# The experts' stage of a two-block model on float32r halves, with weights split on three engines

## The chip, the core and the metric

The kernel runs on one core of a Trainium2 chip. A core has five engines that run their own queues of instructions and wait for each other through semaphores: TensorE (PE, matrix products), VectorE (DVE), ScalarE (ACT), GpSimd (POOL) and SyncE (SP, which here only issues transfers). Sixteen DMA engines move data between the memory of the chip (HBM) and the core's on-chip memory (SBUF). Products go to PSUM, which PE writes and DVE and ACT read. The metric is the device time of one execution in microseconds (us).

## What is computed

Two model blocks one after the other over 2048 tokens of width 1024: a Fourier branch beside grouped-query attention, then latent attention beside an mLSTM, and then a mixture of experts. The part that matters here is the last one: each token goes to 2 of 32 experts; the 4096 pairs, sorted by expert, are cut into blocks of 128 rows, each block of one expert, padded where an expert's rows don't fill it.

```python
P = M + N_EXPERTS * MOE_BLK          # 4096 + 32 * 128 rows
nb = P // MOE_BLK
...
def expert(args):
    xb, e = args                     # 128 x 1024 rows, one expert
    return (jax.nn.silu(xb @ w_g[e]) * (xb @ w_u[e])) @ w_d[e]   # 1024 x 256, 1024 x 256, 256 x 1024

y = lax.map(expert, (x_rows, block_e)).reshape(P, D)
out = jnp.zeros((T + 1, D)).at[row_tok].add(y * row_w[:, None])[:T]
```

All inputs and the output are float32.

## The kernel before

The program is a sequence of stages, each with its own tiles, whose names carry a letter: A (projections), B (Fourier), C (attention), O (output product, twice), D, M, F (second block), T (routing), X (experts), Z (final). The stages don't overlap. T computes which rows and which weights each block takes, and writes the lists `rowtok` and `widx`; X is `stage_experts`, and Z gathers what X has written to `y`.

X works through `NBLK` = 64 blocks, and all of it is written by hand: each engine has its own loop, and its order is the order of the code. For block n:

- POOL (`load`, L2938 to L2947) computes two columns of indices and issues four indirect transfers: 128 rows of x, and the gate, up and down weights of the block's expert, 1 MB each, into one of `NB` = 4 buffers. It waits until the down product of block n - 4 is done (`y_done`).
- PE transposes the rows (`turn`, eight transposes into `psT`, L2980). ACT and DVE copy one half of that each to `xT` (L3043, L3082). PE then multiplies in float32: eight products for gate and eight for up, of 256 columns (`gate_up`, L2991, into one of two `psG`).
- ACT computes the sigmoid as exp, ln(1 + ...) and exp (L3048 to L3050), DVE multiplies twice (`gated`, L3086, L3087), which gives `a`. PE transposes it (`turn_a`, L2999), DVE copies that to `aT` (L3091).
- PE multiplies with the down weights, eight products of 512 columns (`down`, L3009, into `psY`). ACT and DVE copy a half each to `y` (L3055, L3096), and SP stores it.

PE's loop runs, in this order: the transposes of a(n), gate and up of block n + 1, the transposes of x(n + 2), the down product of block n. So ACT and DVE have their work on block n + 1 while PE does the down product of block n.

The stages O and Z already multiply in another way, which the change brings here: each float32 operand is split into a high half, rounded to the type float32r, and a low half, the difference, in the same type; three products (high by high, high by low, low by high) are added up in PSUM:

```python
nc.tensor.matmul(psH[k][:, cols], mh[:, k, kd], wh[:, kd, cols], start=(kd == 0), stop=False)
nc.tensor.matmul(psH[k][:, cols], mh[:, k, kd], wl[:, kd, cols], start=False, stop=False)
mm = nc.tensor.matmul(psH[k][:, cols], ml[:, k, kd], wh[:, kd, cols], start=False, stop=(kd == KD - 1))
```

There ACT makes the high half (a cast, L1203 for weights), DVE the low half (a subtraction, L1278). In stage F POOL does such subtractions too (L2121, L2122), while DVE does others (L2293).

Of the kernel before, what the change touches and what calls it, by code (L numbers as in the profile page):

```python
# [25 lines left out]
P = 128  # L26
# [25 lines left out]
NBLK = 2 * S // P + NE  # L52
# [2823 lines left out]
def stage_experts(nc, d):  # L2876

    KE = DE // P
    NB = 4
    with ExitStack() as stack:  # L2880
# [3 lines left out]
        none = st.sb("none", [P, 2], I32)  # L2884
        wi = st.sb("wi", [P, NBLK], I32)
        ix = st.sb("ix", [P, NB, 2], I32)
        x = st.sb("x", [P, NB, D])
        wg = st.sb("wg", [P, NB, KD * DE])
        wu = st.sb("wu", [P, NB, KD * DE])
        wd = st.sb("wd", [P, NB, KE * D])  # L2890
        xT = st.sb("xT", [P, 2, KD, P])
# [3 lines left out]
        aT = st.sb("aT", [P, KE, P])  # L2895
# [12 lines left out]
        xT_a = st.sem("xT_a")  # L2908
        xT_v = st.sem("xT_v")
# [15 lines left out]
        }  # L2925
        with nc.Block() as block:

            @block.gpsimd
            def _(pool):
# [4 lines left out]
                def load(n, k, free):  # L2934

                    if free:
                        pool.wait_ge(y_done, n - (NB - 1))
                    nc.gpsimd.tensor_tensor(ix[:, k, 0:1], rt[:, bass.ds(n, 1)], none[:, 0:1], ALU.add)  # L2938
                    nc.gpsimd.tensor_tensor(ix[:, k, 1:2], wi[:, bass.ds(n, 1)], none[:, 0:1], ALU.add).then_inc(ix_ready, 1)
                    pool.wait_ge(ix_ready, n + 1)  # L2940
                    nc.gpsimd.tensor_tensor(none[:, 1:2], none[:, 0:1], none[:, 0:1], ALU.add)
                    rows = bass.IndirectOffsetOnAxis(ix[:, k, 0:1], 0)
                    weights = bass.IndirectOffsetOnAxis(ix[:, k, 1:2], 0)
                    pool.indirect_dma_start(x[:, k], None, d["hf"], rows).then_inc(x_loaded[k], 16)
                    pool.indirect_dma_start(wg[:, k], None, views["wg"], weights).then_inc(gu_loaded[k], 16)
                    pool.indirect_dma_start(wu[:, k], None, views["wu"], weights).then_inc(gu_loaded[k], 16)
                    pool.indirect_dma_start(wd[:, k], None, views["wd"], weights).then_inc(wd_loaded[k], 16)  # L2947

                for k in range(NB):
                    load(k, k, False)  # L2950
                with pool.Fori(1, NBLK // NB) as i:
                    for k in range(NB):
                        load(NB * i + k, k, True)

            @block.sync
            def _(sp):
                sp.dma_start(ident[:], d["ident"]).then_inc(c_loaded, 16)
                sp.dma_start(rt[:], d["rowtok"]).then_inc(c_loaded, 16)
                sp.dma_start(wi[:], d["widx"]).then_inc(c_loaded, 16)
# [541 lines left out]
```

## Time and profile before

| | |
|---|---|
| median of 3 runs | 5127.49 us (5126.95 to 5136.96) |
| profiled execution, its own time | 5126.62 us |
| its span | 5125.1 us |
| granted clock of PE, mean | 0.876 |
| PE busy | 4248.8 us (83%) |
| DVE busy | 2614.6 us (51%) |
| ACT busy | 1788.0 us (35%) |
| POOL busy | 971.4 us (19%) |
| X: gate products, 1024 of 128x256 | 233.5 us |
| X: up products, 1024 of 128x256 | 231.5 us |
| X: down products, 512 of 128x512 | 230.4 us |

How to read it: shares of busy time are means over stages with different limits. X is only the stretch from about 4030 to 4784 us, so what the change is worth has to be read there, from the order of time and from the busy times of that stretch, and not from the shares of the whole. Matrix products overlap in the pipeline, so the time of one is taken from the distance of two starts and not from its recorded duration. A clock of 1.00 is 2.4 GHz, 0.50 is 1.2 GHz.

### The profile page before, as it was taken

How to read it: one execution, taken by the hardware profiler on the slowest of the kernel's cores; microseconds unless marked ns; L12 is line 12 of the kernel's file. 1: busy time of each engine (PE TensorE's matmuls, PEld its weight loads, DVE VectorE, ACT ScalarE, POOL GpSimd, SP SyncE). 2: the span in 40 equal slices, each digit the busy share in tenths (PEclk: the TensorE clock that was granted, in tenths of full speed). 3: DMA queues.
4: the chain of work that ended last, by engine and by line, in shares of the span. 5: the costliest groups of instructions: out<-in, count | busy, mean ns of one | idle time of the engine just before them, and what ended most of it. 6: DMA issues, size and time to landing. Idle time of an engine off the chain costs nothing. (4 is left out here: it accounts for less than half of the span.)

```text
span 5125.1 us, 58779 instructions
## 1 busy us (share of the span) xinstructions
PE 4248.8 (83%) x19007; PEld 3072.8 (60%) x19029; DVE 2614.6 (51%) x3983; ACT 1788.0 (35%) x3704; POOL 971.4 (19%) x984
## 2 busy tenths in 40 slices
PE   6999885999997959976552989889787499999588
PEld 5887342666665848853001666667567377777466
DVE  4565897666664320023894688786325122222255
ACT  2221000888885222233100555555221011121355
POOL 0000300000000200000001455563000433333110
PEclk9999897999998979988555799888895799999799
DMA  3211502011112521124303223221441599999432
GB/s 119 66 57 54 146 20 49 17 25 25 25 25 103 171 102 59 65 80 113 76 12 71 60 56 78 66 51 40 159 149 65 210 366 362 367 367 367 168 125 91
DMA packets 246343, 592.59 MB, mean 116 GB/s; under 512 B 65347, under 2 KB 126857, under 8 KB 217277
## 3 DMA queue, kind: packets, MB, share of 16 engines
q1 hardware_dynamic: 194665, 312.95, 19.1%
q0 software_dynamic: 51552, 278.03, 15.3%
q8 instruction: 71, 1.16, 0.1%
q14 instruction: 55, 0.45, 0.0%
HBM read 463.95 MB, written 132.19 MB: 116 GB/s over the span
## 5 line engine op out<-in xcount | busy, mean ns | idle before, releaser
L1012 DVE TENSOR_TENSOR C_el<-C_e,C_eh 128x512 fp32r<-128x512 f32 (+1 forms) x544 | 373.3, 691 | 256.3 <-ACT C_eh L1044 254.5
L1043 ACT ACTIVATE C_e<-C_psS 128x512 f32<-128x512 f32 (+1 forms) x544 | 326.7, 601 | 152.1 <-PE C_psS L1064 120.9
L1044 ACT ACTIVATE C_eh<-C_psS 128x512 fp32r<-128x512 f32 (+1 forms) x544 | 322.9, 594 | 0.0
L656 DVE TENSOR_REDUCE B_mx<-B_ps 128x1 f32<-128x1024 f32 x256 | 296.5, 1216 | 21.6 <-PE B_ps L746 20.6
L2293 DVE TENSOR_TENSOR F_el<-F_e,F_eh 128x512 fp32r<-128x512 f32 x192 | 262.3, 1375 | 75.9 <-ACT F_eh L2426 74.3
L3082 DVE COPY X_xT<-X_psT 128x512 f32<-128x512 f32 x64 | 44.2, 691 | 487.8 <-PE X_psT L2980 487.8
L846 PE MATMUL M_ps<-M_kb,M_qb 96*128 96x512 bf16 (+2 forms) x320 | 147.3, 555 | 148.9 <-DVE M_mx L872 78.7
L337 PE MATMUL A_psG<-A_wh,A_uh 128*128 128x512 f32 (+1 forms) x656 | 252.0, 384 | 22.4 <-DVE A_late L447 8.0
L1063 PE MATMUL C_psS<-C_qs,C_kh 128*128 128x512 f32 (+1 forms) x544 | 221.0, 406 | 47.7 <-DVE C_qs L991 40.8
L338 PE MATMUL A_psG<-A_wl,A_uh 128*128 128x512 f32 (+1 forms) x656 | 249.2, 380 | 0.0
L339 PE MATMUL A_psG<-A_wh,A_ul 128*128 128x512 f32 (+1 forms) x656 | 248.7, 379 | 0.0
L2991 PE MATMUL X_psG<-X_wg,X_xT 128*128 128x256 f32 x1024 | 233.5, 381 | 5.9 <-DMA X_wu<-in_w_up_e,X_ix 5.7
L1090 PE MATMUL C_psO<-C_el,C_vh 128*65 128x512 f32 (+1 forms) x544 | 219.4, 403 | 17.3 <-DVE C_el L1012 17.0
L1247 PE MATMUL O_psH<-O_wh,O_mh 128*128 128x512 f32 x512 | 207.3, 405 | 30.1 <-DVE O_ml L1283 30.1
L2991 PE MATMUL X_psG<-X_wu,X_xT 128*128 128x256 f32 x1024 | 231.5, 379 | 0.0
L3009 PE MATMUL X_psY<-X_wd,X_aT 128*128 128x512 f32 x512 | 230.4, 593 | 1.0 <-DVE X_aT L3091 1.0
L1087 PE MATMUL C_psO<-C_eh,C_vh 128*65 128x512 f32 (+1 forms) x544 | 222.1, 408 | 3.5 <-ACT C_eh L1044 3.5
L1064 PE MATMUL C_psS<-C_qh,C_kl 65*128 65x512 f32 (+1 forms) x544 | 217.7, 400 | 0.0
L1088 PE MATMUL C_psO<-C_eh,C_vl 128*65 128x512 f32 (+1 forms) x544 | 217.2, 399 | 0.0
L1541 PE MATMUL D_psG<-D_wh,D_uh 128*128 128x512 f32 (+2 forms) x512 | 189.6, 370 | 26.5 <-DVE D_ul L1571 26.5
L2991 PEld LDWEIGHTS X_psG<-X_wu,X_xT 128*128 128x128 f32 x1024 | 194.6, 190 | 26.5
L2991 PEld LDWEIGHTS X_psG<-X_wg,X_xT 128*128 128x128 f32 x1024 | 191.3, 192 | 30.1 <-DMA X_wu<-in_w_up_e,X_ix 6.1
(513 smaller groups left out, 9951.1 us busy)
## 6 DMA issues: line engine op xcount, KB each, us to landing
y<-X_y SPq DMA_DIRECT2D x64, 512.0 KB, 4.2
F_xs<-xm SPq DMA_DIRECT2D x64, 256.0 KB, 3.3
A_late<-in_w_in SPq DMA_DIRECT2D x8, 1152.0 KB, 5.2
A_x<-in_x SPq DMA_DIRECT2D x16, 512.0 KB, 4.5
gates<-A_late SPq DMA_DIRECT2D x16, 512.0 KB, 2.7
C_qq<-hT POOLq DMA_DIRECT2D x32, 256.0 KB, 4.4
O_mixed<-attn SPq DMA_DIRECT2D x32, 256.0 KB, 3.6
O_gt<-gates SPq DMA_DIRECT2D x16, 512.0 KB, 4.7
```

The costliest lines, as they stand in the source:

```text
L337: nc.tensor.matmul(out, uh[:, k, kd], wh[:, kd, at], start=(kd == 0), stop=False)
L338: nc.tensor.matmul(out, uh[:, k, kd], wl[:, kd, at], start=False, stop=False)
L339: return nc.tensor.matmul(out, ul[:, k, kd], wh[:, kd, at], start=False, stop=(kd == KD - 1))
L656: nc.vector.reduce_max(mx[:, u // 2, u % 2:u % 2 + 1], ps[u % 2][:], AX_X).then_inc(m_done, 1)
L1012: nc.vector.tensor_tensor(el[0:rows, slot], e[0:rows, slot], eh[0:rows, slot], ALU.subtract).then_inc(el_done, 1)
L1043: nc.scalar.activation(e[0:rows, slot], psS[slot][0:rows], ACT.Exp)
L1044: nc.scalar.activation(eh[0:rows, slot], psS[slot][0:rows], ACT.Exp).then_inc(e_done, 1)
L1063: nc.tensor.matmul(psS[slot][0:rows], kh[:, g, keys], both, start=True, stop=False)
L1087: nc.tensor.matmul(psO[g][0:HD + 1], vh[0:rows, kt, g], eh[0:rows, slot], start=(kt == 0), stop=False)
L2293: nc.vector.tensor_tensor(el[:, slot], e[:, slot], eh[:, slot], ALU.subtract).then_inc(el_done, 1)
L2991: mm = nc.tensor.matmul(psG[k][:, q], xT[:, k, kd], w[:, b, kd * DE:(kd + 1) * DE], start=(kd == 0), stop=(kd == KD - 1))
L3009: mm = nc.tensor.matmul(psY[:, half * 512:(half + 1) * 512], aT[:, j], wd[:, b, j * D + half * 512:j * D + (half + 1) * 512], start=(j == ...
```

## The change

Stage X now multiplies float32r halves. One tile `w` holds gate, up and down weights of a block, in three buffers; `wh` and `wl` hold the halves of two blocks.

- The weights are split in pieces of 128x1024. ACT casts all six pieces of a block to `wh` (four for gate and up, two for down). DVE subtracts for five of them, POOL for the last piece of up (`low`).
- x is turned into `psT` as before; ACT casts all of it to `xh`, DVE subtracts to `xl` once ACT is done. DVE makes both halves of a (`ah`, `al`).
- Gate and up go into one product of 512 columns (two runs of 256), three products for each of the eight parts of the rows: 24. The down product takes 12.
- The loads of a block come in two parts: rows, gate and up once the halves of block n - 3 are made (`load_gu`), down once its low half is made (`load_d`).
- There are 63 blocks instead of 64; the loops are unrolled by 6, and the last 9 blocks stand behind the loop.

```diff
-NBLK = 2 * S // P + NE
+NBLK = 2 * S // P + NE - 1
...
+                def load_gu(n, b, c, first=False):
+
+                    if not first:
+                        pool.wait_ge(t_done, n - NB + 1)
+                        pool.wait_ge(gul_v, 3 * (n - NB) + 3)
+                        pool.wait_ge(gul_p, n - NB + 1)
...
+                def load_d(n, b, c, first=False):
+                    if not first:
+                        pool.wait_ge(dl_ready, 2 * (n - NB) + 2)
...
+                def low(n, b, k):
+                    pool.wait_ge(guh_ready, 4 * n + 4)
+                    q, cols = piece(3)
+                    if not (isinstance(n, int) and n < 2):
+                        pool.wait_ge(g_done, n - 1)
+                    nc.gpsimd.tensor_tensor(wl[:, k, q, cols], w[:, b, q, cols], wh[:, k, q, cols], ALU.subtract).then_inc(gul_p, 1)
+
+                def step(i, r):
+                    n = TURN * i + r
+                    left = NBLK - n if isinstance(n, int) else TURN
+                    if left > 3:
+                        load_d(n + 3, r % NB, (r + 3) % TURN)
+                    if left > 4:
+                        load_gu(n + 4, (r + 1) % NB, (r + 4) % TURN)
+                    if left > 2:
+                        low(n + 2, (r + 2) % NB, r % 2)
...
-                    for q, w in enumerate((wg, wu)):
-                        for kd in range(KD):
-                            mm = nc.tensor.matmul(psG[k][:, q], xT[:, k, kd], w[:, b, kd * DE:(kd + 1) * DE],
-                                                  start=(kd == 0), stop=(kd == KD - 1))
+                def gate_up(n, k):
+                    pe.wait_ge(guh_ready, 4 * n + 4)
+                    pe.wait_ge(gul_v, 3 * n + 3)
+                    pe.wait_ge(gul_p, n + 1)
+                    pe.wait_ge(xh_ready, n + 1)
+                    pe.wait_ge(xl_ready, n + 1)
+                    for kd in range(KD):
+                        cols = slice(kd * DE, (kd + 1) * DE)
+                        high, low = wh[:, k, 0:2, cols], wl[:, k, 0:2, cols]
+                        nc.tensor.matmul(psG[k][:], xh[:, kd], high, start=(kd == 0), stop=False)
+                        nc.tensor.matmul(psG[k][:], xh[:, kd], low, start=False, stop=False)
+                        mm = nc.tensor.matmul(psG[k][:], xl[:, kd], high, start=False, stop=(kd == KD - 1))
...
+                def high_gu(n, b, k, m):
+                    act.wait_ge(gu_loaded[b], 32 * m)
+                    if not (isinstance(n, int) and n < 2):
+                        act.wait_ge(g_done, n - 1)
+                    for i in range(4):
+                        q, cols = piece(i)
+                        nc.scalar.copy(wh[:, k, q, cols], w[:, b, q, cols]).then_inc(guh_ready, 1)
...
-                    nc.scalar.copy(xT[:, k, KD // 2:KD], psT[:, KD // 2:KD]).then_inc(xT_a, 1)
+                    nc.scalar.copy(xh[:], psT[:]).then_inc(xh_ready, 1)
...
+                    if left > 2:
+                        high_gu(n + 2, (r + 2) % NB, r % 2, 2 * i + (r + 2) // NB + 1)
+                    if left > 1:
+                        exps(n + 1, (r + 1) % 2)
+                    if left > 2:
+                        turned(n + 2)
+                    if left > 1:
+                        high_d(n + 1, (r + 1) % NB, (r + 1) % 2, 2 * i + (r + 1) // NB + 1)
+                    back(n, r % 2, 3 * i + r // 2 + 1)
...
+                def low_gu(n, b, k):
+                    if not (isinstance(n, int) and n < 2):
+                        dve.wait_ge(g_done, n - 1)
+                    for i in range(3):
+                        q, cols = piece(i)
+                        dve.wait_ge(guh_ready, 4 * n + i + 1)
+                        nc.vector.tensor_tensor(wl[:, k, q, cols], w[:, b, q, cols], wh[:, k, q, cols], ALU.subtract).then_inc(gul_v, 1)
...
+                    dve.wait_ge(xh_ready, n + 1)
+                    nc.vector.tensor_tensor(xl[:], psT[:], xh[:], ALU.subtract).then_inc(xl_ready, 1)
```

`high_d` and `low_d` are written in the same way for the two pieces of the down weights.

DVE's loop, before: one block of it. `X_aT` is the transposed a, `X_xT` the transposed rows, `X_sg` and `X_a` the gating, `X_y` the half of the output.

```order
L3091 COPY X_aT<-X_psA 128x256
L3081 REGISTER_ALU
L3082 COPY X_xT<-X_psT 128x512
L3086 TENSOR_TENSOR X_sg<-X_psG,X_se 128x256
L3087 TENSOR_TENSOR X_a<-X_psG,X_sg 128x256
L3096 COPY X_y<-X_psY 128x512
```

DVE's loop now, from the halves of a(n) (`X_ah`, `X_al`) over the low halves of the weights of block n + 2 (`X_wl`) and the gating of block n + 1 to the low half of x(n + 2).

```order
L3190 CAST X_ah<-X_psA 128x256
L3192 TENSOR_TENSOR X_al<-X_psA,X_ah 128x256
L3166 ISA
L3167 TENSOR_TENSOR X_wl<-X_w,X_wh 128x1024
L3166 REGISTER_ALU
L3167 TENSOR_TENSOR X_wl<-X_w,X_wh 128x1024
L3166 REGISTER_ALU
L3167 TENSOR_TENSOR X_wl<-X_w,X_wh 128x1024
L3183 TENSOR_TENSOR X_sg<-X_psG,X_se 128x256
L3184 TENSOR_TENSOR X_a<-X_psG,X_sg 128x256
L3178 REGISTER_ALU
L3179 TENSOR_TENSOR X_xl<-X_psT,X_xh 128x1024
```

Behind these stand the two subtractions for the down weights of block n + 1 and the copy to `X_y`. The three subtractions of the gate and up weights stand ahead of the gating, and x's part has moved behind it.

POOL's loop, before: one block of it, index ops and four gathers.

```order
L2937 REGISTER_ALU
L2938 ISA
L2938 TENSOR_TENSOR X_ix<-X_rt,X_none 128x1
L2939 REGISTER_ALU
L2939 TENSOR_TENSOR X_ix<-X_wi,X_none 128x1
L2940 REGISTER_ALU
L2941 TENSOR_TENSOR X_none<-X_none 128x1
L2944 DMA X_x<-hf,X_ix 128x1024
L2945 DMA X_wg<-in_w_gate_e,X_ix 128x2048
L2946 DMA X_wu<-in_w_up_e,X_ix 128x2048
L2947 DMA X_wd<-in_w_down_e,X_ix 128x2048
```

POOL's loop now, from its subtraction for one block to the index ops of a later block's rows, gate and up.

```order
L2976 TENSOR_TENSOR X_wl<-X_w,X_wh 128x1024
L2966 ISA
L2967 TENSOR_TENSOR X_none<-X_none 128x1
L2968 DMA X_w<-in_w_down_e,X_ix 128x2048
L2952 REGISTER_ALU
L2953 ISA
L2955 ISA
L2955 TENSOR_TENSOR X_ix<-X_rt,X_none 128x1
L2956 REGISTER_ALU
L2956 TENSOR_TENSOR X_ix<-X_wi,X_none 128x1
L2957 REGISTER_ALU
L2958 TENSOR_TENSOR X_none<-X_none 128x1
```

The subtraction now stands in POOL's queue ahead of the gathers, and the gather of the down weights comes first, with a tiny op of its own; three gathers follow the last row.

## Rows read from the trace of the kernel before

**Rows 1.** Busy time by stretch, middle of X: span, engines, granted clock, DMA share, GB/s.

```profile
4060.00:4760.00 700.00, 700.00 (x3057) 533.06 (x3056) 150.56 (x305) 138.87 (x305) 256.75 (x420) 1.00 0.95 366
```

**Rows 2.** Order of time, one block of X: start us, us, engine, line, operation, count.

```profile
4306.22 3.62 PE L2991 MATMUL X_psG<-X_wg,X_xT 128*128 128x256 f32 x16
...
4313.13 1.05 PE L2980 MATMUL X_psT<-X_ident,X_x 128*128 128x128 f32 x8
4313.33 0.38 ACT L3048 ACTIVATE X_se<-X_psG 128x256 f32<-128x256 f32 x1 [6.55 <-PE X_psG L2991]
...
4314.01 3.60 PE L3009 MATMUL X_psY<-X_wd,X_aT 128*128 128x512 f32 x8
...
4314.52 0.57 ACT L3043 COPY X_xT<-X_psT 128x512 f32<-128x512 f32 x1
...
4317.67 3.62 PE L2991 MATMUL X_psG<-X_wg,X_xT 128*128 128x256 f32 x16
```

**Rows 3.** Busy time by stretch, two tenths of a block of X, columns as above.

```profile
4309.24:4310.39 1.15, 1.15 (x7) 1.02 (x6) 0.00 (x0) 0.00 (x0) 0.84 (x2) 1.00 0.88 207
...
4311.53:4312.68 1.15, 1.15 (x7) 1.01 (x6) 0.00 (x0) 0.00 (x0) 0.33 (x1) 1.00 1.05 424
```

**Rows 4.** Order of time in stage O, float32r products, first and last of 24.

```profile
3706.05 0.40 PE L1247 MATMUL O_psH<-O_wh,O_mh 128*128 128x512 f32 x1
...
3711.42 0.40 PE L1249 MATMUL O_psH<-O_wh,O_ml 128*128 128x512 f32 x1
```

**Rows 5.** Instructions by tile in stage O, three engines: duration ns min/median/max.

```profile
L1203 ACT CAST O_wh<-O_w x16: 1044/1045/1046, 1618.1 to 3627.8; 128x1024 fp32r<-128x1024 f32 x16
L1278 DVE TENSOR_TENSOR O_wl<-O_w,O_wh x16: 1224/1224/1226, 1619.2 to 3628.9; 128x1024 fp32r<-128x1024 f32 x16
...
L1194 POOL TENSOR_TENSOR O_gm<-O_mixed,O_gt x16: 2338/2402/2420, 1611.8 to 1801.5; 128x1024 f32<-128x1024 f32 x16
```

**Rows 6.** Groups by line, DVE in X: count, busy us, mean ns, idle before, releaser.

```profile
L3096 DVE COPY X_y<-X_psY 128x512 f32<-128x512 f32 x64 | 44.2, 691 | 129.3 <-PE X_psY L3009 129.3
L3086 DVE TENSOR_TENSOR X_sg<-X_psG,X_se 128x256 f32<-128x256 f32 x64 | 26.5, 414 | 22.7 <-ACT X_se L3050 22.7
```

**Rows 7.** Order of time in X, two gathers that POOL issues.

```profile
4307.19 0.95 POOL L2944 DMA_INDIRECT X_x<-hf,X_ix  x1 [0.27 <-issue]
4308.45 0.94 POOL L2945 DMA_INDIRECT X_wg<-in_w_gate_e,X_ix  x1 [0.30 <-issue]
```

**Rows 8.** Order of time in stage F, DVE and POOL.

```profile
2854.66 0.69 DVE L2293 TENSOR_TENSOR F_el<-F_e,F_eh 128x512 fp32r<-128x512 f32 x1
...
2855.27 0.69 DVE L2202 CAST F_vh<-F_va 128x1040 fp32r<-128x1040 f32 x1
...
2856.05 4.98 POOL L2121 TENSOR_TENSOR F_kl<-F_kT,F_kh 97x2048 fp32r<-97x2048 f32 x1 [8.79 <-DVE F_vh L2202]
...
2857.61 8.90 DVE L2293 TENSOR_TENSOR F_el<-F_e,F_eh 128x512 fp32r<-128x512 f32 x2
...
2860.99 4.98 POOL L2122 TENSOR_TENSOR F_ql<-F_qa,F_qh 97x2048 fp32r<-97x2048 f32 x1
...
2904.02 1.75 DVE L2293 TENSOR_TENSOR F_el<-F_e,F_eh 128x512 fp32r<-128x512 f32 x1
2905.16 0.79 POOL L2128 DMA_DIRECT2D attn<-F_ao  x1
```

**Rows 9.** Busy time by stretch, middle of stage Z, columns as in rows 1.

```profile
4860.00:5100.00 240.00, 212.00 (x956) 165.32 (x954) 130.12 (x137) 135.80 (x233) 29.23 (x60) 1.00 0.36 119
```

**Rows 10.** Order of time, start and end of X.

```profile
4029.32 0.18 POOL L2938 TENSOR_TENSOR X_ix<-X_rt,X_none 128x1 int32<-128x1 int32 x1 [2.61 <-DMA X_wi<-widx]
...
4042.20 5.46 PE L2991 MATMUL X_psG<-X_wg,X_xT 128*128 128x256 f32 x16 [5.73 <-DMA X_wu<-in_w_up_e,X_ix]
...
4061.08 1.05 PE L2980 MATMUL X_psT<-X_ident,X_x 128*128 128x128 f32 x8
...
4771.39 3.60 PE L3009 MATMUL X_psY<-X_wd,X_aT 128*128 128x512 f32 x8
```

More of the change, by code:

```diff
@@ L2946, in load @@
-                    pool.indirect_dma_start(wu[:, k], None, views["wu"], weights).then_inc(gu_loaded[k], 16)
-                    pool.indirect_dma_start(wd[:, k], None, views["wd"], weights).then_inc(wd_loaded[k], 16)
-                for k in range(NB):
[L2950 to L2953, printed above, removed]
+                    weights = bass.IndirectOffsetOnAxis(ix[:, c, 1:2], 0)
@@ L2955, in _ @@
+                for k in range(NB):
+                    load_gu(k, k, k, first=True)
+                    load_d(k, k, k, first=True)
+                low(0, 0, 0)
+                low(1, 1, 1)
+                load_gu(3, 0, 3)
+                with pool.Fori(0, (NBLK - REST) // TURN) as i:
+                    for r in range(TURN):
+                        step(i, r)
+                for n in range(NBLK - REST, NBLK):
+                    step(n // TURN, n % TURN)
             @block.sync
@@ L3000, in turn_a, with down @@
                     t.then_inc(at_done, 1)
-                def down(n, b, m):
-                    pe.wait_ge(wd_loaded[b], 16 * m)
+                def down(n, k):
+                    pe.wait_ge(dh_ready, 2 * n + 2)
+                    pe.wait_ge(dl_ready, 2 * n + 2)
                     pe.wait_ge(y_a, n + 1)
@@ L3055, in back, with step @@
                     nc.scalar.copy(y[:, k, 0:512], psY[:, 0:512]).then_inc(y_a, 1)
[L3057 to L3072 removed]
+                def step(i, r):
+                    n = TURN * i + r
+                    left = NBLK - n if isinstance(n, int) else TURN
+                    if left > 2:
[7 more added lines that the diff above has]
+                    back(n, r % 2, 3 * i + r // 2 + 1)
+                high_gu(0, 0, 0, 1)
+                turned(0)
+                high_gu(1, 1, 1, 1)
+                high_d(0, 0, 0, 1)
+                exps(0, 0)
+                turned(1)
+                with act.Fori(0, (NBLK - REST) // TURN) as i:
+                    chain.at(2 * TURN * i + 2)
+                    for r in range(TURN):
+                        step(i, r)
+                chain.at(2 * (NBLK - REST) + 2)
+                for n in range(NBLK - REST, NBLK):
+                    step(n // TURN, n % TURN)
             @block.vector
@@ L3090, in a_turned @@
                     dve.wait_ge(at_done, n + 1)
-                    nc.vector.tensor_copy(aT[:], psA[:]).then_inc(aT_ready, 1)
+                    if not (isinstance(n, int) and n == 0):
+                        dve.wait_ge(y_done, n)
+                    nc.vector.tensor_copy(ah[:], psA[:]).then_inc(ah_ready, 1)
+                    dve.wait_ge(ah_ready, n + 1)
+                    nc.vector.tensor_tensor(al[:], psA[:], ah[:], ALU.subtract).then_inc(aT_ready, 1)
                 def evacuate(n, k, m):
```

173 lines of the change are left out of this document (96 added, 77 removed).

## The prediction

> **What bounds the kernel now.** I read the busy time of the experts' stretch first. From 4060 to 4760 us TensorE (PE) is busy 700 of 700 us at a granted clock of 1.00 (2.4 GHz), VectorE (DVE) 151, ScalarE (ACT) 139 and GpSimd (POOL) 257, and the DMA engines are at a share of 0.95 with 366 GB/s [rows 1]. So PE is the bound of this stage, and DMA is close behind. The order of time shows one block [rows 2]: from the start of one block's gate product to that of the next, 4306.22 to 4317.67, is 11.45 us: 6.91 for gate and up (to 4313.13), 0.88 for the eight transposes, 3.66 for the down product with two more transposes (a quarter of the eight: 0.22). Over the stage it is (4771.39 - 4061.08) / 62 = 11.457 us [rows 10]. A block moves 366 x 11.45 = 4.19 MB, and since DMA rests 5% of the time, it could not go under 0.95 x 11.457 = 10.9 us if nothing about the transfers changed. Within a block the rate swings between 207 GB/s (rows of x and the store of y) and 424 (weights) [rows 3].
>
> **TensorE.** A float32r product over 512 columns starts every (3711.42 - 3706.05) / 23 = 0.2335 us at the full clock; the two rows are the first and last of 24 in a row [rows 4]. Now 24 of them make gate and up: 5.60 us for 6.91. Twelve make the down product: 2.80 for 3.44. With 0.88 and 0.22 a block's PE work falls to 9.50 us, 1.95 less. No row shows moving columns that come in two runs of 256, as the joint gate and up product has them; I take the contiguous price. The bound above is the interval at half the clock, about 0.43; nothing excludes a small gain, which PE's slack below would hide.
>
> **What the other engines get.** ACT casts: six of 128x1024 from SBUF at 1.045 us [rows 5], one from PSUM that I price alike, the three activations (1.19 us until the next op starts: 4313.33 to 4314.52 [rows 2]) and half of y (0.57, as the copy there): 9.1 us. DVE: five subtractions of 128x1024 at 1.224 [rows 5], a sixth for x's low half alike, four ops of 256 columns at 0.414, and 0.691 for y [rows 6]: 9.69 by durations. But a 0.69 us op of DVE is followed 0.61 us later by the next [rows 8] (the first two), so ten such steps save 0.08 each, and the two pairs that wait for each other give back 0.04: 9.1 us, with 9.7 as the upper end. POOL: one subtraction of 128x1024, for which the nearest row is a two-input op of that size, 2.34 to 2.40 us [rows 5]; four gathers, issued 1.26 us apart (4307.19, 4308.45) [rows 7]; four tiny index ops: about 8.3 us. Every engine fits into 11.45, and PE would be the bound again at 9.5, if nobody waited. The order of their queues and one resource decide.
>
> **The resource.** The trace of stage F shows DVE and POOL excluding each other [rows 8]. POOL runs a subtraction of two SBUF tensors from 2856.05 for 4.98 us and the next from 2860.99. Two DVE subtractions, also of two SBUF tensors and 0.69 us when alone, start at 2857.61 and take 8.90 together: the first ends after POOL's first, the second after POOL's second. So an op of one waits for a whole op of the other, and they take turns. In the new stage DVE's five weight subtractions and POOL's one are of that kind; DVE's ops on PSUM are not.
>
> **One block, laid out.** Let zero be the end of gate and up of block n+1 on PE, and s the time at which DVE starts the gating of that block. ACT follows PE: activations 0.2 to 1.4, cast of x (n+2) to 2.35, two casts of the down weights to 4.3, y to 4.8, four casts of gate and up of block n+3 to 8.7 (0.97 each). POOL's subtraction waits for the fourth: it runs from 8.75 to 11.15. DVE from s: gating 0.8, x's low half done at s + 2.05, two down subtractions to s + 4.25, y to s + 4.85, the two on a to s + 5.65, three gate and up subtractions. PE's next gate and up waits for x's low half, so it starts at s + 2.1, and the period is T = s + 2.1 + 5.6 = s + 7.7. If DVE came to its three subtractions after 11.15, it would not wait; with s as small as PE alone would have it (1.5) it comes at 7.15, is inside them at 8.75, and POOL's op cuts in: DVE then falls behind by 2.4. Once behind, s + 5.65 is just past 8.75, POOL has the resource first, and DVE's three end at 11.15 + 3 x 1.15 + 0.2 (a tiny op of POOL that takes its turn) = 14.8. The next block starts gating there, so s' = 14.8 - T, or s + s' = 7.1. The mean is s = 3.55 and **T = 11.25 us**. Check: DVE's work 9.1, its wait from 9.2 to 11.15, and 0.2 are 11.25. PE idles 1.75 us a block, behind DVE. POOL is done with its loads 8.1 us into its next period, 0.65 before it is needed. A block's weights are issued some 19 us before ACT casts them, against 10.9 of transfer, so three buffers suffice; DMA runs at 373 GB/s, share 0.97. The idle does not cost the clock: in the final stage PE is busy 212 of 240 us with the clock at 1.00 [rows 9].
>
> **The sum.** Start: gate and up weights of block 0 land at 4042.20, as before [rows 10]. Then come four casts (to 4046.1); POOL issues three blocks' loads first (twelve gathers from 4029.32, to about 4046.3) and its subtraction ends at 4048.7. Then the first product runs partly at the 1.2 GHz level: 16 products took 5.46 there for 3.62 later [rows 2, 10], 1.85 more, as before. Block 0's gate and up ends near 4056.2, then activations, x's cast and low half (3.8) and 5.6: block 1's ends at 4065.6 instead of 4061.08, 4.5 late. Then 61 periods instead of 62, for one block is gone: 4065.6 + 61 x 11.25 = 4751.9 instead of 4771.39, 19.5 earlier. The last down product is 0.6 shorter. The route stage's arrays with 63 instead of 64 columns and the shorter constants are worth less than I can see. Together -20: the profiled execution took 5126.62, the median is 5127.49, 0.9 more, so 5107. Of the 20 us, 11.4 are the block that is gone and some 13 the period; the start gives 4.5 back.
>
> **Rivals.** Each 0.1 us of T is worth 6.1 us.
> First, the mild one, on the other side: **POOL's subtraction comes in behind DVE's first** (it needs only 0.5 us of delay in ACT or POOL). Then DVE waits the whole 2.4: T = 9.1 + 2.4 + 0.2 = 11.7, and 12.0 with more turns for tiny ops: 5135 to 5153. DVE's steps without overlap (9.7) end in the same place. The point from which it decides is T = 11.55, where the lost period eats the saved block.
> Second, **the gathers hold the resource too.** POOL's four gathers are 0.94 us each, and if they excluded DVE's weight subtractions as POOL's own do, the resource would be held 5 x 1.224 + 2.4 + 4 x 0.94 + 0.8 = 13.1 us a block: 61 x 1.65 + 4.5 - 11.5 = +94, 5221. Against it: a direct transfer that POOL issued from 2905.16 to 2905.95 lies beside a DVE subtraction that ends at 2905.77, where an op that excluded it would have had to wait [rows 8] (the last two); but no row shows a gather beside one.
> The Trainium skill (SBUF — State Buffer, "SBUF: two separate sides") says that descriptors of a transfer issued from GpSimd cannot be written while VectorE holds the shared ports in a two-port mode, so that the DMA engines starve; by it this rival would be the likely one if two SBUF inputs counted as such a mode. No run here shows it.
> Third, **the waits cost less than I think**, and DMA ends last at 10.9 us: 5126.6 + 4 - 11.5 - 34, 5086. For it: the share of 0.95. Against it: the turns that DVE and POOL take [rows 8].
> The Trainium skill (SBUF — State Buffer, "A bandwidth-pool intuition that's wrong") gives about 358 GB/s from HBM for a core; by that, as an estimate, a block of 4.19 MB needs 11.7 us, and the time would be that of the mild rival. The rows of this stage show more, 366 for 700 us and 424 within a block, so the measurement decides.
> Fourth, **PE is the bound**, with transfers at 424 GB/s throughout (9.9 us): T = 10, 5031. That needs both the slow stretch of the transfers [rows 3] and the exclusion gone.
>
> **Chances.** The forecast (T 11.1 to 11.4, 5098 to 5117) 0.40. DMA as the floor 0.13. PE as the bound 0.04. The mild rival 0.33, of which 0.20 fall within 0.2% of the time before (5117 to 5138) and 0.13 above. The gathers, or a product that is slow on two runs of columns, 0.10. A change of 0.2%, 10 us, is about what a measurement of this kernel can tell from none. So faster 0.57, same 0.20, slower 0.23. The range leaves out the fourth rival and the gathers, 0.14 together, and the end of the mild rival: 5083 (DMA's floor) to 5155 (T = 12.05).
>
> **What would show it.** After: gate and up as groups of 24 products of about 0.234 us; a block period of 11.25; PE idle some 1.7 us a block, ended by DVE's subtraction for x's low half; DVE with hardly any idle, and the first of its three gate and up subtractions at some 3 us instead of 1.2, ending as POOL's ends; POOL's subtraction at 2.4 us. Wrong would be: POOL's op far longer than 2.4 or two of DVE's three stretched (mild rival); gathers longer than 0.95 us, or all five of DVE's stretched (second); PE or ACT waiting for the weights' DMA (third); DVE idle and PE full (fourth).

## The result and the profile after

The changed kernel is slower: 5200.68 us (5194.82 to 5205.16) against 5132.23 us of the kernel before beside it, a ratio of 1.0127 with the interval 1.0099 to 1.0155. The forecast was 5107 us with a range of 5083 to 5155. The profiled execution took 5205.16 us.

The loss lies in the experts' stage. From ScalarE's table load at its start to that of the next stage it took 757.9 us before (4026.62 to 4784.53) and takes 819.0 now, 61 us more instead of 20 less:

```profile
4043.93 1.28 ACT L3090 ACT_TABLE_LOAD   x1 [60.13 <-PEq L84]
...
4862.89 1.28 ACT L3353 ACT_TABLE_LOAD   x1 [3.87 <-PEq L84]
```

The stages ahead of X have the same code in all kernels, yet X starts at 4022 to 4048 us in the profiled executions. So below each kernel is judged by three things: its median, the length of this stage in the profiled execution, and the mean distance between the transposes of x of one block and the next over the last 60 steps.

The busy time of the same stretch as in [rows 1], with the same columns, shows the new picture in one line:

```profile
4060.00:4760.00 700.00, 576.36 (x2523) 475.37 (x2524) 530.15 (x610) 463.24 (x613) 537.67 (x500) 0.90 0.92 336
```

No engine is full: PE 82%, DVE 76%, ACT 66%, POOL 77%. The granted clock is 0.90 instead of 1.00, and the transfers move 336 GB/s instead of 366. Where neither an engine nor the transfers are full (share 0.92), a loop of waits is what to look for. The waits of the same stretch (engine, line and tile that waited, whom for; total us, times, longest) name its members:

```profile
ACT X_se L3119 <- PE X_psG L3044: 227.2, 55, 8.3
DVE X_sg L3183 <- ACT X_se L3121: 159.7, 54, 6.7
...
PE X_psG L3042 <- issue: 109.2, 27, 4.2
POOL X_none L2967 <- DVE X_wl L3175: 99.3, 27, 4.7
```

PE waits 27 times, about 4 us each, while some 56 blocks go by: in every second one. The distances show the same: from the fourth step on they alternate between 9.38 us (once 9.6) and 15.1 to 16.6, up to the last but one. The short one is the PE work of a block without any wait (predicted 9.50). The mean is (4836.57 - 4086.84) / 60 = 12.50 us, for 11.25 predicted and 11.457 before.

Here is one round of the loop in order of time (start us, us, engine, line, operation, and in brackets the idle time before it and what ended it). POOL's L2967 is the small index operation that carries the down load's wait; L2976 is its subtraction:

```profile
4417.63 2.35 DVE L3175 TENSOR_TENSOR X_wl<-X_w,X_wh 128x1024 fp32r<-128x1024 f32 x2
...
4420.06 0.20 POOL L2967 TENSOR_TENSOR X_none<-X_none 128x1 int32<-128x1 int32 x1 [3.42 <-DVE X_wl L3175]
4420.40 0.96 POOL L2968 DMA_INDIRECT X_w<-in_w_down_e,X_ix  x1
4421.38 1.17 POOL L2955 TENSOR_TENSOR X_ix<-X_rt,X_none 128x1 int32<-128x1 int32 x1
4422.51 1.17 POOL L2956 TENSOR_TENSOR X_ix<-X_wi,X_none 128x1 int32<-128x1 int32 x1
4423.76 1.07 POOL L2958 TENSOR_TENSOR X_none<-X_none 128x1 int32<-128x1 int32 x1
4424.98 0.96 POOL L2960 DMA_INDIRECT X_x<-hf,X_ix  x1 [0.15 <-issue]
4426.24 0.94 POOL L2961 DMA_INDIRECT X_w<-in_w_gate_e,X_ix  x1 [0.30 <-issue]
4427.48 1.55 POOL L2962 DMA_INDIRECT X_w<-in_w_up_e,X_ix  x1 [0.30 <-issue]
4429.05 2.53 POOL L2976 TENSOR_TENSOR X_wl<-X_w,X_wh 128x1024 fp32r<-128x1024 f32 x1
...
4431.68 0.77 PE L3042 MATMUL X_psG<-X_wh,X_xh 128*128 128x512 f32 x1 [4.18 <-issue]
...
4438.59 1.05 PE L3030 MATMUL X_psT<-X_ident,X_x 128*128 128x128 f32 x8
4438.79 0.38 ACT L3119 ACTIVATE X_se<-X_psG 128x256 f32<-128x256 f32 x1 [6.79 <-PE X_psG L3044]
...
4440.11 0.42 DVE L3183 TENSOR_TENSOR X_sg<-X_psG,X_se 128x256 f32<-128x256 f32 x1 [5.18 <-ACT X_se L3121]
...
4442.15 2.35 DVE L3175 TENSOR_TENSOR X_wl<-X_w,X_wh 128x1024 fp32r<-128x1024 f32 x2
...
4444.58 0.20 POOL L2967 TENSOR_TENSOR X_none<-X_none 128x1 int32<-128x1 int32 x1 [3.18 <-DVE X_wl L3175]
```

How to read it: the code of one step puts into POOL's queue, in this order, the down load of block n+3, the other loads of n+4, and the subtraction of n+2; so within a step the subtraction stands last, behind the gathers. The down load waits for DVE's down subtractions of block n (L3175). Everything behind that wait is late with it, the subtraction too, and that one is needed at once: PE's gate and up product of n+2 starts 0.10 us after it ends (the profile names no releaser for this wait, "issue"; the same 0.10 us stands behind 26 of the 29 such waits of the stage, 0.21 behind three). From this product follow the activations, the gating, x's low half and then DVE's down subtractions of block n+2, which release POOL again. One round takes 4444.58 - 4420.06 = 24.52 us, and it leads from block n to block n+2, so it is the time of two blocks. Its parts: 11.52 on POOL (4420.06 to 4431.58), 6.91 for the product (4431.68 to 4438.59), 5.99 for ACT and DVE, and 0.10 of handing over. This round is one of the short ones; two blocks take 24.5, 24.8 or 25.9 us in turn, 25.0 in the mean.

Two of these parts are longer than their price. The index operations took 0.18 us in the kernel before [rows 10]; here are all of the stage (duration ns min/median/max):

```profile
L2955 POOL TENSOR_TENSOR X_ix<-X_rt,X_none x63: 184/345/1187, 4046.8 to 4810.7; 128x1 int32<-128x1 int32 x63
L2956 POOL TENSOR_TENSOR X_ix<-X_wi,X_none x63: 177/191/1178, 4047.0 to 4811.0; 128x1 int32<-128x1 int32 x63
...
L2962 POOL DMA_INDIRECT X_w<-in_w_up_e,X_ix x63: 933/942/1691, 4050.2 to 4814.1; - x63
L2968 POOL DMA_INDIRECT X_w<-in_w_down_e,X_ix x63: 952/961/1772, 4051.5 to 4822.4; - x63
```

An index operation that meets a DVE subtraction takes 1.17 to 1.19 us, about the length of that subtraction, and some gathers take 1.7 instead of 0.95. And PE's products after the long wait come at the lower clock level (1.2 GHz) for 2.7 us here; of the 29 such rounds 18 have 2.7 to 3.5 us of it and 11 have 4.8 to 6.1. The second and the last slow one in this round, then the first three at the full level:

```profile
4432.24 0.63 PE L3043 MATMUL X_psG<-X_wl,X_xh 128*128 128x512 f32 x1
...
4433.95 0.63 PE L3044 MATMUL X_psG<-X_wh,X_xl 128*128 128x512 f32 x1
4434.38 0.47 PE L3042 MATMUL X_psG<-X_wh,X_xh 128*128 128x512 f32 x1
4434.69 0.40 PE L3043 MATMUL X_psG<-X_wl,X_xh 128*128 128x512 f32 x1
4434.92 0.40 PE L3044 MATMUL X_psG<-X_wh,X_xl 128*128 128x512 f32 x1
```

The distance is 0.427 us between the slow ones, 0.23 between the others. So the product takes 6.91 us and not 5.6; over the 29 rounds it loses 1.3 to 2.8 us, 1.9 in the mean.

### The profile page after: what moved, and what is told of

Its sections match the earlier page's. It is cut to its first block and busy times, and to the rows that moved or that the text cites. A ratio compares the mean times of both kernels' runs of the same rounds, so it can differ in the third digit from the quotient of the medians.

```text
span 5203.2 us, 59745 instructions
## 1 busy us (share of the span) xinstructions
PE 4195.7 (81%) x18727; PEld 3071.7 (59%) x18727; DVE 3054.1 (59%) x4356; ACT 2163.5 (42%) x4077; POOL 1295.1 (25%) x1103
## 5 line engine op out<-in xcount | busy, mean ns | idle before, releaser
L3042 PE MATMUL X_psG<-X_wh,X_xh 128*128 128x512 f32 x504 | 227.5, 451 | 137.5 <-issue 109.2
L3167 DVE TENSOR_TENSOR X_wl<-X_w,X_wh 128x1024 fp32r<-128x1024 f32 x189 | 246.1, 1355 | 67.1 <-ACT X_wh L3102 67.1
L3102 ACT CAST X_wh<-X_w 128x1024 fp32r<-128x1024 f32 x252 | 245.4, 1052 | 18.7 <-DMA X_w<-in_w_up_e,X_ix 18.7
L3044 PE MATMUL X_psG<-X_wh,X_xl 128*128 128x512 f32 x504 | 220.1, 437 | 0.0
L3043 PE MATMUL X_psG<-X_wl,X_xh 128*128 128x512 f32 x504 | 219.5, 436 | 0.0
L3042 PEld LDWEIGHTS X_psG<-X_wh,X_xh 128*128 128x128 f32 x504 | 110.6, 220 | 166.7 <-issue 129.9
```

What stands on the lines that cost most here:

```text
L3042: nc.tensor.matmul(psG[k][:], xh[:, kd], high, start=(kd == 0), stop=False)
L3102: nc.scalar.copy(wh[:, k, q, cols], w[:, b, q, cols]).then_inc(guh_ready, 1)
L3167: nc.vector.tensor_tensor(wl[:, k, q, cols], w[:, b, q, cols], wh[:, k, q, cols], ALU.subtract).then_inc(gul_v, 1)
```

## The experiments

The theory to be tested: **the order of POOL's queue** closes a loop over two blocks, and turns and clock make it long. The rivals: the mutual exclusion of DVE and POOL by itself, whatever the order; the length of POOL's subtraction; the clock. In all ten kernels the index operation of L2967 writes one of three spare columns in turn instead of always the same; nothing else is different but what the diffs show. (e5, which has these columns and one block more, keeps the changed kernel's distance, 12.55 us for 12.50, so the columns by themselves change nothing.) The results in one table; the ratio is to the kernel before on the same chip (5125 to 5129 us in these comparisons), X is the stage between the two table loads of the profiled execution, T the mean distance of the last 60 steps:

| kernel | median us | ratio, interval | X, us | T, us |
|---|---|---|---|---|
| before | 5132.23 | 1 | 757.9 | 11.46 |
| after | 5200.68 | 1.0127, 1.0099 to 1.0155 | 819.0 | 12.50 |
| e1_low_first | 5129.44 | 1.0009, 0.9995 to 1.0023 | 761.9 | 11.60 |
| e2_wait_last | 5128.43 | 1.0006, 0.9993 to 1.0020 | 754.7 | 11.43 |
| e8_wait_first | 5110.45 | 0.9972, 0.9959 to 0.9984 | 737.9 | 11.18 |
| e9_index_ahead | 5136.38 | 1.0015, 1.0001 to 1.0029 | 761.6 | 11.57 |
| e6_warm | 5151.97 | 1.0043, 1.0026 to 1.0060 | 779.0 | 11.84 |
| e4_pool_64 | 5092.27 | 0.9944, 0.9928 to 0.9961 | 717.1 | 10.82 |
| e5_64_blocks | 5197.62 | 1.0128, 1.0109 to 1.0147 | 832.5 | 12.55 |
| e3_dve_all | 5045.41 | 0.9852, 0.9835 to 0.9868 | 675.4 | 10.11 |
| e10_excl | 5075.10 | 0.9912, 0.9894 to 0.9931 | 701.1 | 10.53 |
| e7_y_act | 5044.27 | 0.9832, 0.9816 to 0.9849 | 666.4 | 9.97 |

### The order alone: three ways out of the loop

```diff
                 def step(i, r):
+                    if left > 2:
+                        low(n + 2, (r + 2) % NB, r % 2)
                     if left > 3:
                         load_d(n + 3, r % NB, (r + 3) % TURN)
                     if left > 4:
                         load_gu(n + 4, (r + 1) % NB, (r + 4) % TURN)
-                    if left > 2:
-                        low(n + 2, (r + 2) % NB, r % 2)
```

e2 has the order load_gu, low, load_d; e8 has load_d, low, load_gu.

> GpSimd's subtraction of block n+2 goes ahead of the down load of n+3 (which waits for VectorE's down subtraction) and of the loads of n+4; every instruction stays. Queue theory (the wait in front of the subtraction makes a loop over two blocks, 12.48 us a block in the changed kernel): the alternation of 9.4 and 15.5 us goes, T is the 11.25 of the forecast, TensorE waits about 1.8 us a block for VectorE's x-low: 5201 - 61 x 1.23 = 5126, between 5110 and 5145. Resource theory (VectorE and GpSimd exclude each other, whatever the order): the same operations still take turns, T stays over 12.2, 5183 to 5205. Clock theory (idle costs TensorE's clock first of all): T falls only if the long idle goes; it says no number of its own.

> The order on GpSimd is loads of n+4, subtraction of n+2, down load of n+3: the one wait is behind the subtraction, but three gathers still stand ahead of it. Queue theory: the loop over VectorE's down subtraction is cut as well, T 11.25 to 11.6, 5126 to 5150. If it is not the wait but the length of the loads ahead of the subtraction that counts, T stays near 12.2 to 12.5, 5183 to 5201. Resource theory: 5183 to 5205.

> The down load with its wait stays ahead of GpSimd's subtraction, the three gathers and the index operations of block n+4 go behind it. The loop over two blocks (24.5 us in the changed kernel) then lacks the 7.7 us from the first index operation (4421.38) to the subtraction (4429.05): 16.8 us for two blocks, under what the engines need anyway. Loop theory: the wait alone does no harm, T as with the subtraction ahead of everything, 11.4 to 11.6, 5125 to 5140. If the wait in itself is the trouble, whatever stands behind it: T stays over 12, 5175 to 5205.

Measured: T 11.60, 11.43 and 11.18, stages of 761.9, 754.7 and 737.9 us. All three give the loss back with no instruction added, taken away or shortened, so neither the exclusion nor the length of POOL's subtraction, whatever the order, explains it by itself. e8 tells most: there the wait still stands ahead of the subtraction, and only the other loads have gone behind it. It ran better than expected (5110, below the 5125 to 5140; the kernel before ran 7 us faster in that comparison than beside the changed kernel, which is half of the difference). So a wait in front does no harm by itself here; what stands between it and the work that is needed at once makes the loop long.

One block of e8 in order of time, DVE and POOL (the third row is the second of the three subtractions that the first row takes together):

```profile
4404.22 5.69 DVE L3167 TENSOR_TENSOR X_wl<-X_w,X_wh 128x1024 fp32r<-128x1024 f32 x3
...
4404.77 2.92 POOL L2976 TENSOR_TENSOR X_wl<-X_w,X_wh 128x1024 fp32r<-128x1024 f32 x1 [0.48 <-ACT X_wh L3102]
...
4405.35 3.42 DVE L3167 TENSOR_TENSOR X_wl<-X_w,X_wh 128x1024 fp32r<-128x1024 f32 x1
...
4410.62 1.21 DVE L3179 TENSOR_TENSOR X_xl<-X_psT,X_xh 128x1024 fp32r<-128x1024 f32 x1
...
4411.98 0.47 PE L3042 MATMUL X_psG<-X_wh,X_xh 128*128 128x512 f32 x1 [0.72 <-DVE X_xl L3179]
```

POOL's subtraction lies inside DVE's three, which take 5.69 us instead of 3.49, PE then waits for x's low half, and the block takes 11.2 us. That is the length of the forecast, but not its layout: there the first of the three was to be stretched to some 3 us, and here the first keeps 1.22 and the second takes 3.42. POOL comes in behind DVE's first, which is the order of the mild rival, and DVE loses 2.2 us, not the 1.95 of the layout. DVE is busy for 546.6 of 550 us, so of a block some 8.9 us are its work, 2.2 the time it is held and 0.1 idle; the rival had 9.1 + 2.4 + 0.2 = 11.7. The stage is 20.0 us shorter than before (757.9 - 737.9), and 20 was the forecast; the medians show 15 (8 to 21 by the interval). That the number agrees is in part luck.

e1 and e2 don't get as far, for different reasons. In e1 the loads go out behind the subtraction, so ACT now waits for transfers, which again delays the subtraction. The waits of 4100 to 4650 us in e1:

```profile
ACT X_wh L3102 <- DMA X_w<-in_w_up_e,X_ix: 146.3, 47, 5.8
POOL X_wl L2976 <- ACT X_wh L3102: 87.2, 44, 4.7
```

In e2 POOL's subtraction meets DVE's down subtractions instead of the gate and up ones: these take 1.99 us in the mean instead of 1.22, PE waits up to 1.9 us, and the clock is at 0.94 to 0.95 (e8: 1.00). Two groups of DVE in e2, 4100 to 4700 us (count, busy us, mean ns, idle before), then POOL's subtraction and PE's first product behind it in one block, and the busy times of 4100 to 4650 us:

```profile
L3175 DVE TENSOR_TENSOR X_wl<-X_w,X_wh 128x1024 fp32r<-128x1024 f32 x104 | 203.4, 1994 | 0.0
L3167 DVE TENSOR_TENSOR X_wl<-X_w,X_wh 128x1024 fp32r<-128x1024 f32 x159 | 185.3, 1216 | 0.0
...
4438.54 2.37 POOL L2976 TENSOR_TENSOR X_wl<-X_w,X_wh 128x1024 fp32r<-128x1024 f32 x1
...
4441.01 0.47 PE L3042 MATMUL X_psG<-X_wh,X_xh 128*128 128x512 f32 x1 [1.86 <-issue]
...
4100.00:4650.00 550.00, 488.41 (x2202) 401.64 (x2201) 509.91 (x526) 395.77 (x526) 501.41 (x429) 0.94 0.99 364
```

PE's wait ends with POOL: in every block from the seventh to the sixtieth the product starts 0.10 us after POOL's subtraction, in e2 and in e9 below alike. And POOL itself waits for nobody there: it is busy for 501 of 550 us (e9: 504), and the rest are gaps of at most 0.3 us between its own instructions. So once the wait no longer holds it, POOL's own work is the bound, 11.4 to 11.6 us a block where the prediction had 8.3. The difference is about the time that its short operations and gathers lose beside DVE's subtractions (1.19 us for an index operation, 1.76 to 1.94 for a gather in this block).

### The parts of the loop, one at a time

e9 moves two index operations ahead of the wait, e6 keeps PE at work in the wait, and e4 cuts POOL's subtraction to 64 of its 1024 columns, leaving the others out; the order stays as in the changed kernel.

```diff
 # e9, POOL's step; load_gu then leaves its two index operations out
+                    if left > 4:
+                        index(n + 4, (r + 4) % TURN)
                     if left > 3:
                         load_d(n + 3, r % NB, (r + 3) % TURN)
 # e6, PE's step; idr is ident in float32r, nobody reads psD
+                    if left > 1 and r % 2 == 0:
+                        warm(14)    # matmul(psD, idr, idr broadcast to 512 columns)
                     if left > 1:
                         gate_up(n + 1, (r + 1) % 2)
 # e4, POOL's subtraction, from block 2 on
                     if not (isinstance(n, int) and n < 2):
                         pool.wait_ge(g_done, n - 1)
+                        cols = slice(PIECE, PIECE + 64)
```

> Order as in the changed kernel, but the two index operations of block n+4 go ahead of the down load's wait. They stand in the loop over two blocks with 1.17 us each (4421.38 to 4423.76: 2.4 us) where they take 0.19 beside an idle VectorE. If what lengthens the loop is that GpSimd's short operations wait a whole subtraction of VectorE each: 25.0 - 2.4 = 22.6 for two blocks, T 11.3, 5201 - 61 x 1.2 = 5128, 5115 to 5145. If the gathers behind them take over the waiting, some 1 us less in two blocks, T 12.0, 5165 to 5180. If they are not on the loop: 5190 to 5205.

Measured 5136 us, T 11.57: as expected where the index operations' turns lie on the loop. Two blocks take 1.86 us less (2 x (12.50 - 11.57)) and not the whole 2.4, because POOL's own work now binds: it no longer waits for DVE. The two operations still take 1.17 and 1.19 us, but in time in which POOL had waited before. Two operations on one column each, ahead of the wait instead of behind it, are worth 57 us of the stage (819.0 - 761.6).

> Order as in the changed kernel; ahead of the gate and up product of every odd block, in which TensorE waits 4.2 us, it makes 14 products of 512 columns into a bank that nobody reads (3.2 us at the full clock). They fit into the wait. If the wait costs TensorE its clock and the slow products lie on the loop over two blocks: 1.8 us less in two blocks, T 11.6 to 11.7, 5146 to 5155. If the clock is beside the point (the loop is held by other engines): 5195 to 5205. If the products themselves come in the way: above 5205.

Measured 5152 us, T 11.84: as expected where the clock lies on the loop. The granted clock is 1.00 instead of 0.90. PE in e6, the 14 products and the gate and up product behind them:

```profile
4398.67 3.45 PE L3038 MATMUL X_psD<-X_idr 128*128 128x512 f32 x14
4403.12 0.47 PE L3049 MATMUL X_psG<-X_wh,X_xh 128*128 128x512 f32 x1 [1.01 <-issue]
...
4403.90 0.40 PE L3049 MATMUL X_psG<-X_wh,X_xh 128*128 128x512 f32 x1
...
4404.59 0.39 PE L3049 MATMUL X_psG<-X_wh,X_xh 128*128 128x512 f32 x1
```

Every third product is shown: 0.78 and 0.69 us for three, the full level. More work for PE made the kernel faster; two blocks take 1.32 us less. That is about two thirds of the 1.9 us that the slow products had cost in the mean: the long steps are 13.8 us instead of 15.1 to 16.6, but the short ones are now 9.8 instead of 9.38, as PE waits some 0.2 us for POOL's subtraction in these too.

> From block 2 on GpSimd's subtraction makes 64 of its 1024 columns (the rest of the low half keeps that of blocks 0 and 1), the order is kept, with the wait ahead of it. Queue theory: the loop over two blocks keeps all but some 2.2 us of the subtraction: T 12.48 - 1.1 = 11.4, somewhat less if the clock holds: 5120 to 5140, and TensorE still waits in every second block, ended by GpSimd. Resource theory: with the long operation gone nothing is stretched, no alternation, T 10.9 or less: 5105 or less.

Measured 5092 us, T 10.82: the number is in the range of the resource theory, below the 5120 of the queue theory. But that rival expected no alternation, and blocks of 9.38 us still alternate with 11.7 to 13.5, and PE still waits in every second one, 2.1 us. So the length of the subtraction is one more part of the loop: two blocks take 3.36 us less, of which 2.0 are the operation (2.53 to 0.50). The rest I had left out: in 18 of 28 rounds PE now keeps its full clock behind the wait, and the loss to slow products falls from 1.9 us to 0.6 in the mean.

### The block that is gone

```diff
-NBLK = 2 * S // P + NE - 1
+NBLK = 2 * S // P + NE
```

> The changed kernel with 64 blocks as before. One block more costs one mean period: 5200.7 + 12.5 = 5213, 5208 to 5220; the block that the change leaves out is worth 12.5 us in its own order (11.5 in the order before). If the block's end is hidden behind the next stage, under 5205.

The stage is 13.5 us longer (832.5 - 819.0), T 12.55. The median, 5197.62, lies below the 5208 to 5220 expected, where the expectation would have had the block's end hidden. The two comparisons are too wide to tell: the ratios to the kernels before are 1.0128 and 1.0127, with intervals of 10 and 14 us to each side. By the stage of one profiled execution each the block is worth what was expected; by the medians it stays open.

### What POOL's share is worth

In e3 DVE makes all four gate and up subtractions and POOL only loads. e10 is e3 with a subtraction on POOL that nobody waits for. e7 is e3 with y copied by ACT alone.

```diff
 # e3, DVE; POOL's step without low, and the waits for gul_p gone
-                    for i in range(3):
+                    for i in range(4):
                         q, cols = piece(i)
 # e10, on top of e3: POOL's low, at its old place in the step
+                    nc.gpsimd.tensor_tensor(scr[:], scr[:], scr[:], ALU.subtract).then_inc(scr_set, 1)
 # e7, on top of e3: ACT's back; DVE's evacuate gone
-                    nc.scalar.copy(y[:, k, 0:512], psY[:, 0:512]).then_inc(y_a, 1)
+                    nc.scalar.copy(y[:, k], psY[:]).then_inc(y_a, 1)
```

> VectorE makes all four gate and up subtractions, GpSimd only loads; the order of the loads is kept. VectorE's work by durations is 9.1 + 1.15 = 10.25 us a block, with GpSimd's short operations in turn 10.5 or a little more. Queue theory: nothing that is needed soon stands behind the down load's wait, T is the larger of 10.5 and the 10.9 of the transfers: 5201 - 61 x 1.58 = 5105, 5080 to 5115. Resource theory: the long operation of GpSimd is gone too, the same or lower. If gathers and short operations hold VectorE up, T is 11.5 or more, 5141 and up.

Measured 5045 us, T 10.11, below all the numbers expected. Less help made the kernel faster. Busy time from 4300 to 4500 us in e3 (columns as above):

```profile
4300.00:4500.00 200.00, 189.75 (x907) 157.28 (x906) 198.63 (x239) 165.29 (x218) 172.24 (x158) 1.00 1.01 415
```

DVE is the bound, 99% busy, with subtractions of 1.218 us in the mean, not stretched. The index operations and gathers beside them are (POOL in e3, 4060 to 4680 us):

```profile
L2959 POOL DMA_INDIRECT X_x<-hf,X_ix x58 | 101.9, 1758 | 8.8 <-issue 0.6
...
L2954 POOL TENSOR_TENSOR X_ix<-X_rt,X_none 128x1 int32<-128x1 int32 x58 | 68.5, 1182 | 1.0
L2955 POOL TENSOR_TENSOR X_ix<-X_wi,X_none 128x1 int32<-128x1 int32 x58 | 68.1, 1174 | 0.0
```

So where POOL's short operations and DVE meet, POOL pays and DVE does not. The floor of 10.9 us that I had expected from the transfers isn't there: they run at 415 GB/s.

> The version in which VectorE makes all subtractions (T 10.11, 5045), with a subtraction of 128x1024 on GpSimd at its old place in the order, on a tile of its own that nobody reads: the price of sharing alone, without anybody waiting for the result. If an operation of the one keeps the other out for its whole length, VectorE (99% busy) loses the 2.4 us of it in every block: T 12.2 to 12.5, 5172 to 5191. If the two run side by side where nobody waits for a result: T 10.1 to 10.3, 5045 to 5057.

Neither of the two expectations: 5075 us, T 10.53 (10.46 for most blocks). One block of e10:

```profile
4408.15 2.38 DVE L3175 TENSOR_TENSOR X_wl<-X_w,X_wh 128x1024 fp32r<-128x1024 f32 x2
4410.45 0.68 DVE L3197 COPY X_y<-X_psY 128x512 f32<-128x512 f32 x1
4411.06 0.41 DVE L3190 CAST X_ah<-X_psA 128x256 fp32r<-128x256 f32 x1
4411.50 0.42 DVE L3192 TENSOR_TENSOR X_al<-X_psA,X_ah 128x256 fp32r<-128x256 f32 x1
4411.84 4.94 DVE L3167 TENSOR_TENSOR X_wl<-X_w,X_wh 128x1024 fp32r<-128x1024 f32 x4
...
4410.23 2.06 POOL L2978 TENSOR_TENSOR X_scr<-X_scr 128x1024 f32<-128x1024 f32 x1
```

POOL's operation starts as DVE leaves its down subtractions, and most of it (4410.23 to 4411.84) lies beside DVE's three operations on PSUM, which keep their length. Only the rest holds DVE up: the four subtractions take 4.94 us instead of 4.62. The price of the exclusion is 0.35 us here and 2.2 in e8. By these two traces it is set by which DVE operations POOL's meets.

> As the version in which VectorE makes all subtractions (10.11 us a block, VectorE 99% busy), and y leaves PSUM by one copy of 1024 columns on ScalarE in place of a half on each: VectorE 10.11 - 0.6 = 9.5, ScalarE 8.25 + 0.5 = 8.8, TensorE 9.4. If VectorE is the bound, T falls to 9.5 or 9.6: 5045 - 61 x 0.55 = 5012, 5008 to 5020. If the transfers are (share 1.01 at 415 GB/s), T stays at 10.0 to 10.1, 5038 to 5048, and ScalarE waits for the weights.

Measured 5044 us: in the range of the second case, the transfers; T, 9.97, is just below it. DVE is down to 96% (191.64 of 200 us), the transfers are at a share of 1.00 to 1.02, ACT waits for the weights of w_up 54 times in 550 us, and T no longer follows DVE. The version is 1.7% faster than the kernel before (0.9816 to 0.9849), no different from e3.

## Why the prediction was wrong

**The failed step** is one sentence of the layout: "POOL is done with its loads 8.1 us into its next period, 0.65 before it is needed". It let the loads start right behind the subtraction. But the first of them, the down load, waits for DVE's down subtractions, which by the same layout end at s + 4.25 = 7.8 us after the zero of the period; the loads and the subtraction behind them are 8.3 us by price. So by the layout's own numbers the subtraction could not end before 16.1, and 11.15 was written down. (The 8.1 of that sentence counts the subtraction as well; the loads alone come to 5.9, done 5.8 us into the next period.) The wait was visible in the code; I had not asked of POOL's queue what stands between the wait and the subtraction.

Even with that wait the loop would not have bound at the prices of the prediction: 8.3 on POOL, 5.6 for the product, 1.4 of activations, 0.8 of gating, 1.25 for x's low half and 2.2 for the down subtractions are 19.6 us for two blocks, under 2 x 11.25. It took two more wrong terms to make 24.5:
- **The turns of the small operations.** I gave them 0.2 us a block, on DVE. They fall on POOL, about 1 us for each that meets a subtraction, and gathers can take turns as well, so POOL's part of the loop is 11.52 us instead of 8.3. e9 shows that they lie on the loop. e2 and e9 show more: even where POOL waits for nobody its work takes 11.4 to 11.6 us a block, so this term alone was enough to miss 11.25 in those orders.
- **The clock.** "The idle does not cost the clock", from a stage whose waits are spread otherwise [rows 9], failed: after each wait of 4.2 us the product takes 6.9 to 8.4 us instead of 5.6. e6 shows that this lies on the loop: without it two blocks take 1.32 us less.

Point by point, the other terms:
- Moving columns in two runs cost nothing: the products come at 0.23 us, as priced; a block's PE work is 9.38 us (9.50 predicted).
- ACT's cast is 1.05 us and DVE's subtraction 1.22, as in [rows 5]; POOL's subtraction 2.47 in the mean (2.4).
- The start: the first product begins 23.4 us after the stage's start, for 22.1 predicted. From the first to the last transposes of 61 steps the difference to the forecast is 61 x (12.48 - 11.25) = 75 us. Together with the forecast of -20 and some 6 us of start and end this gives the +61 of the stage.
- DVE's work: the savings that the prediction names give 8.9 to 9.0 us, not the 9.1 it goes on with. e3 bears out the smaller number: 99% of 10.11, less one subtraction of 1.15, is 8.9.
- The layout's sum, 11.25, comes out in e8 (11.2 us, the stage 20 us shorter), but by another layout: POOL comes in behind DVE's first subtraction, as the mild rival had it, DVE loses 2.2 us, and its smaller work makes up for that.
- The mild rival's sum (11.7 to 12.0) was too long: its mechanism, as e8 has it, gives 11.2. The kernels e1, e2 and e9 (T 11.4 to 11.6, within 0.2% of before) lie nearer to it in time but are held by other things: waits for transfers in e1, POOL's own work in e2 and e9.
- "The gathers hold the resource": not for DVE, whose subtractions keep 1.218 us in e3; the gathers themselves wait. The sign named for this rival, gathers longer than 0.95 us, came true in the changed kernel (up to 1.77), while its mechanism did not.
- The floor of the transfers at 10.9 us was wrong: T goes down to 9.97. A share of 0.95 was no measure of how far they could be pushed.

None of the rivals was a loop through the queue of the helper engine. The range ended at 5155, the upper end of the mild rival; the only rival above it, the gathers at 5221, had been left out, and 5201 lies near it for another reason.

On the exclusion the Trainium skill (SBUF — State Buffer, "Who interferes with whom") says that a VectorE instruction with two SBUF inputs contends with a GpSimd instruction that reads SBUF, and that the one which comes second is blocked until the first ends. The traces agree: 0.18 us becomes 1.17 for an operation on one column, and DVE's operations with one input in PSUM stay at 0.68, 0.41 and 0.42 beside POOL's in e10.

## What to carry to other kernels

When a helper engine gets work that is needed at once, write down its queue in order and price everything between its latest wait and that work; then close the chain back to what releases the wait, and compare its length with as many periods as it spans. Small operations in that chain count at their price in company, not alone, and so does the helper's work as a whole: in e2 and e9 it was the bound. And a busy engine may lose less by doing the piece itself than by taking turns with a helper: here e3, with one subtraction more on DVE, took 144 us off the changed kernel's stage (819.0 - 675.4).

## What the runs showed of the hardware that I had not expected

- An index operation of one column on GpSimd took 0.18 to 0.2 us alone and 1.17 to 1.19 beside VectorE's subtractions of two SBUF tensors; gathers took 0.95 and up to 1.77 (1.94 in e2). VectorE's subtractions beside them kept 1.218 us.
- After 4.2 us of idle in every second block TensorE ran at the 1.2 GHz level for 2.7 to 6.1 us and lost 1.3 to 2.8 us on the 24 products of one block's gate and up. After 2.1 us in every second block it kept the 2.4 GHz level in 18 of 28 cases (e4, granted clock 0.97); after 1.9 to 2.1 us in two blocks of three it fell in 21 of 36 (e2) and 22 of 34 (e9, both 0.94). So in these runs the length of the one wait did not settle it. Filling the idle with 14 products that nobody reads kept the clock at 1.00 and gained 40 us of the stage.
- The transfers of this stage ran at 412 to 421 GB/s for hundreds of us (e3, e7), at a share of 1.00 to 1.02, where the kernel before moved 366 at 0.95. The Trainium skill (SBUF — State Buffer, "A bandwidth-pool intuition that's wrong") gives about 358 GB/s from HBM for a core, as the 716 of a stack divided by two cores. This kernel runs on one core alone, and e3's 415 lies above the figure. An eighth of the 4.19 MB of a block is the store of y, so by estimate some 363 GB/s of the 415 are reads, near the figure; no run here has a second core at work or separates reads from stores. The 11.7 us a block that the prediction estimated from it did not hold: e7 took 9.97.
